# First attention walked in two halves of heads, with half of the value projection moved into its steps, and one reordering of VectorE in the mLSTM

### Which function is being tuned?

```python
q, k, v = split(x @ w_qkv)                 # 8 heads: q, k of 2 x 64, v of 128
q, k = rotary(q) * 64 ** -0.5, rotary(k)
for b in range(4):                         # blocks of 128 queries; keys 0 .. (b + 1) * 128
    p = softmax(where(mask, q_b @ k.T, NEG_INF))       # two score maps for each head
    o_b = (p[0] - lam * p[1]) @ v
y = (rms_norm(o, g_sub) * (1 - lam_init)) @ w_o
...
# mLSTM, for each head, forward and backward over time
w = exp(dlog - m_row);  s = (q @ k.T) * w
h = (s @ v) / max(abs(sum(s)), exp(-m_row))
```

### Which lines change?

Three parts. The attention goes through the heads 0 to 3 of all query blocks first, then 4 to 7. The last value group is no longer one group of the projection: token tile 0 is multiplied whole into PSUM bank 7 ahead of the attention, tile 1 around the scores of units 0 to 3, and tiles 2 and 3 in eight pieces of six matmuls, one in each odd step of the first 16; outputs of the units 0 to 16 share bank 6, and VectorE keeps an output (`keep_o`) at the head of its step, not at its end. ScalarE keeps the values of tiles 0 to 2, VectorE those of tile 3; weight splits move from steps 4 to 14 to steps 12 to 22, and the root of the first 24 sums comes one step later. In the mLSTM, VectorE weighs the even units ahead of the next mask.

```diff
+FIRST = [(b, 4 * half + h) for half in range(2) for b in range(TILES) for h in range(4)]
+LATE = U1 // 2
+def out_bank(u):
+    return 6 + u % 2 if u > LATE else 6
...
             peak(0)
             for k in range(U1 + 3):
+                if 3 <= k <= LATE + 3:
+                    keep_o(k - 3)
+                if k == LATE + 1:
+                    dve.wait_ge(w_used, used.add(DC // 2))
+                    run(dve.tensor_copy(vtok[:, 3, BANKF:D], ps[:, 7, :]), free)
                 if 1 <= k <= U1:
                     mix(k - 1)
                 if k + 1 < U1:
                     peak(k + 1)
-                if k == 2:
-                    dve.wait_ge(w_used, used.add(DC // 2))
-                    run(dve.tensor_copy(vtok[:, 0:2, BANKF:D], ps[:, 4:6, :]), free)
-                if k >= 3:
+                if k > LATE + 3:
                     keep_o(k - 3)
...
             for u in range(2 * MH + 1):
+                if u % 2 == 0 and u < 2 * MH:
+                    weigh(u)
                 if u + 1 < 2 * MH:
                     mask(u + 1)
-                if u < 2 * MH:
+                if u % 2:
                     weigh(u)
...
-            for g in range(6):
+            for g in range(5):
...
+            def late_values(t, u):
...
+                for c in range(2):
+                    k = 2 * u + c
+                    mm = three(ps[:, 7, :], xhi[:, k, tok], xlo[:, k, tok], whi[:, s, c, :], wlo[:, s, c, :], k == 0, k == DC - 1)
...
+            for u in range(4):
+                late_values(0, u)
+            pe.wait_ge(acc_free, 5)
+            scores(0)
+            scores(1)
+            late_values(1, 0)
+            late_values(1, 1)
+            scores(2)
+            late_values(1, 2)
+            scores(3)
+            late_values(1, 3)
...
             def values(u):
...
-                if u >= 2:
+                if u > LATE + 1:
                     pe.wait_ge(o_kept, u - 1)
+                elif u:
+                    pe.wait_ge(o_kept, u)
+                if u == LATE:
+                    pe.wait_ge(v_kept, 3)
+                    pe.wait_ge(acc_free, 6)
...
                 if 1 <= k <= U1:
                     turn_probs(k - 1)
+                if k < LATE and k % 2:
+                    late_values(2 + k // 8, k // 2 % 4)
...
                 if k >= 2:
                     values(k - 2)
```

More of the change, by code:

```diff
@@ L359, in build @@
         v_kept = sem("v_kept")
+        v_full = sem("v_full")
         orecip = sem("orecip")
@@ L710, in _, with keep_values @@
             act.activation(lams[:, 2:4], lams[:, 0:2], ACT.Exp).then_inc(lam_exp, 1)
+            def keep_values(t):
+                act.wait_ge(v_full, t + 1)
+                act.copy(vtok[:, t, BANKF:D], ps[:, 7, :]).then_inc(v_kept, 1)
             def exps(u):
-                nk = (u // HEADS + 1) * P
+                nk = (FIRST[u][0] + 1) * P
                 act.wait_ge(max_ready, u + 1)
@@ L726, in keep_turned_o @@
                                    ACT.Identity, scale=gsub[:, 1:2]).then_inc(oh_ready, 1)
+            keep_values(0)
             for u in range(4):
                 exps(u)
-            act.wait_ge(w_used, 24)
-            act.copy(vtok[:, 2:4, BANKF:D], ps[:, 6:8, :]).then_inc(v_kept, 1)
+            keep_values(1)
             for k in range(U1 + 4):
+                if k == 8:
+                    keep_values(2)
                 if 4 <= k < U1:
                     exps(k)
-                if k in (4, 6, 8, 10):
+                if k in (12, 14, 16, 18):
                     split()
-                if k == 12:
+                if k == 20:
                     act.wait_ge(rope_done, 4)
@@ L740, in _ @@
                     split(dst=wo_hi[0])
-                if k == 14:
+                if k == 22:
                     split(dst=wo_hi[1])
-                if k == U1:
+                if k == U1 + 1:
                     act.wait_ge(oms_ready, 1)
@@ L754, in _ @@
                     u = k - 4
-                    b, h = divmod(u, HEADS)
+                    b, h = FIRST[u]
                     act.wait_ge(o_kept, u + 1)
@@ L759, in _ @@
                     act.activation(osq[:, :], otok[:, b, h * P:(h + 1) * P], ACT.Square,
-                                   accum_out=oss[:, u:u + 1]).then_inc(o_sq, 1)
+                                   accum_out=oss[:, b * HEADS + h:b * HEADS + h + 1]).then_inc(o_sq, 1)
             keep_turned_o(0)
@@ L1032, in _ @@
             pool.wait_ge(orecip, 1)
-            pool.wait_ge(o_kept, 3 * HEADS)
+            pool.wait_ge(o_kept, U1 - 4)
             pool.tensor_tensor(*scaled_o(0, 4, 8), ALU.mult).then_inc(on_pool, 1)
@@ L1263, in keep_o @@
             def keep_o(u):
-                b, h = divmod(u, HEADS)
+                b, h = FIRST[u]
                 dve.wait_ge(o_full, u + 1)
-                run(dve.tensor_scalar(otok[:, b, h * P:(h + 1) * P], ps[:, 6 + u % 2, 0:P], rl[:, u, 0:1], None, ALU.mult), ok)
+                run(dve.tensor_scalar(otok[:, b, h * P:(h + 1) * P], ps[:, out_bank(u), 0:P], rl[:, u, 0:1], None, ALU.mult), ok)
             peak(0)
             for k in range(U1 + 3):
+                if 3 <= k <= LATE + 3:
[3 more added lines that the diff above has]
+                    run(dve.tensor_copy(vtok[:, 3, BANKF:D], ps[:, 7, :]), free)
                 if 1 <= k <= U1:
@@ L1273, in _ @@
                     peak(k + 1)
-                if k == 2:
-                    dve.wait_ge(w_used, used.add(DC // 2))
-                    run(dve.tensor_copy(vtok[:, 0:2, BANKF:D], ps[:, 4:6, :]), free)
-                if k >= 3:
+                if k > LATE + 3:
                     keep_o(k - 3)
-                if k == U1 - 1:
-                    dve.wait_ge(o_sq, 3 * HEADS)
+                if k == U1:
+                    dve.wait_ge(o_sq, U1 - 4)
                     run(dve.tensor_scalar(oss[:, 0:3 * HEADS], oss[:, 0:3 * HEADS], 1.0 / P, LN_EPS, ALU.mult, ALU.add), oms)
-                if k == U1:
+                if k == U1 + 1:
                     dve.wait_ge(osd_ready, 1)
@@ L1993, in _ @@
                     pe.wait_ge(acc_free, g - 1)
-                token_group(between=lambda u: turn_rotated(g - 1) if 1 <= g <= 4 and u == 1 else first_scores(u) if g == 5 else None)
+                token_group(between=lambda u: turn_rotated(g - 1) if g >= 1 and u == 1 else None)
                 free.add()
-            pe.wait_ge(acc_free, 6)
-            pe.wait_ge(v_kept, 1)
+            def late_values(t, u):
+                tok = slice(t * P, (t + 1) * P)
+                s = (pair.mod(RING) + u) % RING
+                if t == 0:
+                    pair_ready(u)
+                if u == 0:
+                    pe.wait_ge(v_kept, t) if t else pe.wait_ge(acc_free, 4)
+                for c in range(2):
+                    k = 2 * u + c
+                    mm = three(ps[:, 7, :], xhi[:, k, tok], xlo[:, k, tok], whi[:, s, c, :], wlo[:, s, c, :], k == 0, k == DC - 1)
+                if t < 3 and u == 3:
+                    mm.then_inc(v_full, 1)
+                if t == 3:
+                    mm.then_inc(w_used, 1)
+            for u in range(4):
[9 more added lines that the diff above has]
+            late_values(1, 3)
+            free.add()
             def turn_probs(u):
@@ L2003, in turn_probs @@
                     pe.wait_ge(at_ready, u - 1)
-                for j in range(u // HEADS + 1):
+                for j in range(FIRST[u][0] + 1):
                     mm = pe.transpose(ps[:, 4 + u % 2, j * P:(j + 1) * P], attn[:, u % 2, j * P:(j + 1) * P], ident[:, :])
@@ L2008, in values @@
             def values(u):
-                b, h = divmod(u, HEADS)
+                b, h = FIRST[u]
                 pe.wait_ge(at_ready, u + 1)
-                if u >= 2:
+                if u > LATE + 1:
                     pe.wait_ge(o_kept, u - 1)
+                elif u:
[3 more added lines that the diff above has]
+                    pe.wait_ge(acc_free, 6)
                 for j in range(b + 1):
-                    mm = pe.matmul(ps[:, 6 + u % 2, 0:P], attnT[:, u % 2, j * P:(j + 1) * P],
+                    mm = pe.matmul(ps[:, out_bank(u), 0:P], attnT[:, u % 2, j * P:(j + 1) * P],
                                    vtok[:, j, h * P:(h + 1) * P], start=(j == 0), stop=(j == b))
@@ L2022, in _ @@
                     turn_probs(k - 1)
+                if k < LATE and k % 2:
+                    late_values(2 + k // 8, k // 2 % 4)
+                    if k == LATE - 1:
+                        pair.add(DC // 2)
                 if k >= 2:
```

### Where does the old version spend its time?

How to read it: one execution, slowest core, us unless ns; L and a number is a source line. 1 busy time by engine, 2 the same in 40 slices (tenths; PEclk the granted TensorE clock), 3 DMA queues, 4 the chain that set the end, 5 groups by cost and what they waited for, 6 DMA issues and landing times.

```text
span 2214.8 us, 29293 instructions
## 1 busy us (share of the span) xinstructions
PE 1990.0 (90%) x10761; PEld 1429.0 (65%) x10762; DVE 674.5 (30%) x1112; ACT 585.2 (26%) x984; POOL 675.6 (31%) x382
## 2 busy tenths in 40 slices
PE   8997899999999999999999999997895898777774
PEld 6874688888888878888888776765684332222221
DVE  2348641111034235101003666543537010000002
ACT  2126423333212222333222223654421000000000
POOL 4422134444434452444443433331241011011100
PEclk9997999999999999999999999999897899999998
DMA  7411023233223342323223332220156899999996
GB/s 210 113 52 54 20 86 95 95 96 102 92 71 105 99 129 85 96 95 95 95 95 95 100 95 67 67 77 1 57 197 254 341 423 426 426 426 426 424 420 244
DMA packets 155408, 362.55 MB, mean 164 GB/s; under 512 B 16671, under 2 KB 88863, under 8 KB 130752
## 3 DMA queue, kind: packets, MB, share of 16 engines
q1 hardware_dynamic: 142880, 341.35, 41.7%
q10 hardware_dynamic: 7664, 11.71, 2.0%
q0 software_dynamic: 4784, 8.40, 1.0%
HBM read 355.64 MB, written 14.68 MB: 167 GB/s over the span
## 4 chain that ended last, share of the span: by engine, by line
PE 70%; DMA 16%; DVE 11%; issue 2%; ACT 1%; POOL 0%; SPq 0%; POOLq 0%; DVEq 0%; ACTq 0%
PE ps L1772 20%; PE ps L1774 20%; PE ps L1773 20%; DMA wpair<-l_expert 13%; PE ps L2296 5%; DMA xg<-x2d,nowi 2%; PE ps L2194 1%; DVE hres L1170 1%; DVE nmax L1250 1%; PE ps L2175 1%; DVE attn L1260 1%; DVE ratio L1257 1%; DVE hres L1165 1%; PE ps L2121 1%; PE ps L2132 0%
## 5 line engine op out<-in xcount | busy, mean ns | idle before, releaser
L1016 POOL TENSOR_TENSOR wlo<-wraw,whi 128x1024 fp32r<-128x1024 f32 (+2 forms) x244 | 570.8, 2344 | 928.7 <-ACT whi L651 928.1
L1772 PE MATMUL ps<-xhi,whi 128*128 128x512 f32 (+2 forms) x1196 | 461.6, 386 | 1.7 <-DVE v L1398 1.6
L1774 PE MATMUL ps<-xhi,wlo 128*128 128x512 f32 (+2 forms) x1196 | 459.0, 384 | 0.0
L1773 PE MATMUL ps<-xlo,whi 128*128 128x512 f32 (+2 forms) x1196 | 458.7, 383 | 0.0
L651 ACT CAST whi<-wraw 128x1024 fp32r<-128x1024 f32 (+2 forms) x244 | 245.9, 1014 | 608.7 <-PE ps L1774 571.2
L2296 PE MATMUL ps<-wpair,mx 128*32 128x512 f32 (+1 forms) x1920 | 223.2, 611 | 70.6 <-DMA wpair<-l_expert 69.4
L1772 PEld LDWEIGHTS ps<-xhi,whi 128*128 128x128 f32 x1196 | 225.2, 188 | 46.9 <-issue 2.4
L1774 PEld LDWEIGHTS ps<-xhi,wlo 128*128 128x128 f32 x1196 | 225.1, 188 | 43.5
L1773 PEld LDWEIGHTS ps<-xlo,whi 128*128 128x128 f32 x1196 | 225.2, 188 | 42.6
L2296 PEld LDWEIGHTS ps<-wpair,mx 128*32 128x32 f32 x1920 | 68.0, 112 | 224.5 <-issue 224.4
L1324 DVE TENSOR_TENSOR scr<-scr,ps 128x1024 f32<-128x1024 f32 x22 | 26.9, 1221 | 400.0 <-ACT scr L803 400.0
(11 more groups left out here) (383 smaller groups left out, 2362.3 us busy)
## 6 DMA issues: line engine op xcount, KB each, us to landing
wpair<-l_expert SPq DMA_DIRECT2D x180, 1024.0 KB, 26.0
wraw<-ffn_w_gate SPq DMA_DIRECT2D x88, 256.0 KB, 2.8
wraw<-ffn_w_up SPq DMA_DIRECT2D x88, 256.0 KB, 3.0
wraw<-ffn_w_down SPq DMA_DIRECT2D x44, 512.0 KB, 3.4
wraw<-w_in SPq DMA_DIRECT2D x36, 512.0 KB, 3.6
wraw<-attn_w_qkv SPq DMA_DIRECT2D x24, 512.0 KB, 8.7
wraw<-conv_w_in SPq DMA_DIRECT2D x96, 128.0 KB, 2.2
epair<-l_expert SPq DMA_DIRECT2D x12, 1024.0 KB, 16.9
```

Of the source, the lines that this page charges most:

```text
L1016: pool.tensor_tensor(l, wraw[:, s, :, 0:cols], h.bitcast(F32), ALU.subtract).then_inc(w_lo, 1)
L1772: pe.matmul(dst, ahi, bhi, start=start, stop=False)
L1773: pe.matmul(dst, ahi, blo, start=False, stop=False)
L1774: return pe.matmul(dst, alo, bhi, start=False, stop=stop)
```

### How long did it take before?

| what | before |
|---|---|
| median of 3 runs (lowest, highest) | 2218.88 us (2214.19, 2219.89) |
| profiled execution: its time, its span | 2216.64 us, 2214.8 us |
| busy share TensorE / VectorE / ScalarE / GpSimd | 90% / 30% / 26% / 31% |
| attention, 160 to 170 us: TensorE busy, VectorE busy, granted clock | 5.87 us, 9.06 us, 0.50 |
| attention, 170 to 180 us | 8.09 us, 8.93 us, 0.50 |
| attention, 190 to 200 us | 9.14 us, 8.50 us, 0.52 |
| attention, 210 to 220 us | 7.42 us, 9.01 us, 1.00 |
| last value group, 140 to 150 us | 10.00 us, 0.71 us, 1.00 |

### Did it help?

The edit hardly moved the run time (-0.24%).

| what | before | after |
|---|---|---|
| median of 20 runs (lowest, highest) | 2219.48 us (2214.19, 2228.96) | 2213.42 us (2209.01, 2219.94) |
| profiled execution's span | 2214.8 us | 2208.9 us |

The ratio is 0.9976, with a 95% interval of 0.9966 to 0.9985: the kernel became faster, by 5.3 us (0.0024 x 2219), somewhere between 3.3 and 7.5 us. About 11 us were forecast.

A forecast was written before the change was run, and what follows sets the result against it. VectorE was taken to bound the attention, and its order of mask and weighing to hold up TensorE in the mLSTM. From 2218.9 us, 1 us for the attention and 10 for the mLSTM gave about 2208 us, range 2199 to 2219.

The forecast's parts named there:

- the attention's term: Attention: an earlier start mostly given back by longer odd steps; 1 us gained, anywhere from 14 lost to 6 gained.
- The exchange of an earlier start for longer odd steps: Attention: steps begin about 10.9 us earlier, but eight pieces of 1.36 us in the chain give 10.9 us back.
- The start: Ahead of the attention's steps: 48 matmuls moved away start them 10.9 us earlier; a 1.5 us wait for copies goes.
- a denser TensorE: Attention: TensorE may lose less time at half clock than the 40 us of before; part of the 1 us gained.
- the 9 us busy in 10: Attention: VectorE is busy some 9 us of every 10, and TensorE waits for it.
- The mLSTM's term: mLSTM: weighing ahead of the mask saves 2.9 us at each of four even units, 11.6 us, of which 10 counted.
- ScalarE's exponentials: mLSTM: they may become the next limit, so 10 us of the 11.6 are counted.
- The side named for slower: First 16 attention steps: half clock makes pieces 2.7 us, losing 15 to 20 us: 2226 us; chance of slower 0.08.

### Why was the prediction wrong?

**The outcome's main cause.** The gain is the mLSTM's: with VectorE's new order there alone the kernel took 0.9944 of the time before (12.4 us less). The attention gives part of it back, since its value pieces lie in a chain: with each piece put behind the step's values, and no other edit, the whole kernel took 0.9928 instead of 0.9976, some 10 us less. A part of these 10 us is not the chain but where GpSimd's work happened to fall (below). Alone, the new attention took 1.0013 of the time before (0.9995 to 1.003), 2.9 us more.

**The step that failed: the attention's term.** It was put at 1 us gained; it costs about 3 us by the run alone and about 7 us by the difference between the whole change and the mLSTM's part. So the sum of 11 us shrank to 5.3 us, 2213.42 us where 2208 us were forecast. The exchange of an earlier start for longer odd steps came as forecast; the size was off, at four places, two of which the sum did not hold at all:

- *The start.* The steps were to begin 10.9 us earlier and to lose a wait of 1.5 us for the copies of the values. The mix of unit 2, with one piece of 1.36 us ahead of it, should then have come 11 us earlier; it came 8.4 us earlier (157.71 and 149.28 us). A wait for a copy is still there, now ScalarE's copy of tile 1 (TensorE's first piece waits for it until 146.32 us), and the first keeping waits for the first values.
- *The end was not in the sum.* With the heads in two halves, the sums of the first three query blocks are ready only after unit 27, so their root comes one step later. TensorE waited 1.90 us for it and then multiplied at half clock: from the mix of unit 30 to the first residual sum 32.06 us instead of 29.43, 2.6 us lost. With the root issued at its old step that stretch took 30.3 us: VectorE waited 1.35 us for the sums instead, so the first matmul behind came only 0.25 us sooner, but it ran at full clock. So 1.8 of the 2.6 us go with the root's later place, and some 0.9 us remain with the new order.
- *The clock gave nothing that a run shows.* The forecast counted a little for a denser TensorE. It did run at full clock from 160 to 180 us where it had 0.50 before. The chain through VectorE set the pace in both kernels, and from 190 to 220 us the granted clock was 0.62 to 0.83.
- *VectorE beside GpSimd was not in the sum.* The instruction `ratio` in each mix takes 0.22 us alone and up to 2.01 us beside a weight split of GpSimd. Over the 32 units this made 8.4 us before and 5.2 us after (estimates: the sum of its durations, 15.43 and 12.24 us, less 32 x 0.22), so a part of the 9 us busy in 10 that the forecast took for VectorE's pace was this. In the kernel after it struck in unit 15, with 2.01 us; TensorE then waited 3.12 us and ran at half clock, and units 15 and 16 took 11.8 us from mix to mix, against 7.3 us where the pieces were multiplied ahead of the steps. So about 3 us of the attention's loss are neither the piece nor the start (estimate: 4.5 us less one piece of 1.36). No run changed only where the splits stand, nor only the order of the heads.

**What held.** Each odd step grew by about the piece: units 9, 11 and 13 took 4.00, 4.23 and 4.48 us from mix to mix, against 2.75, 3.01 and 3.15 us where the pieces were multiplied ahead of the steps; that is 1.2 to 1.3 us for a piece of 1.36. Units 3, 5 and 7 grew by 0.9 to 1.1 us. Multiplying the pieces ahead of the steps left the whole time where it was (0.9979 against 0.9976). VectorE's wait for the values went from 0.3 to 18.1 us. The Trainium skill says in "PSUM — Partial Sum Buffer", section "Engine vs sequencer instructions", that VectorE's queue is strictly first in, first out and that matmuls start in program order; the trace agrees: the mix that was ready at its inputs stood behind the keeping, and the values behind the piece.

The mLSTM's term held as well: 10 us forecast, 9.1 us in the traces, 12.4 us (8.7 to 16.0) timed alone. Mask 3 no longer holds weigh 2 back, and the numerators of unit 2 follow their row after 1.00 us instead of 3.97 us. What took a part back was not ScalarE's exponentials but VectorE itself: ahead of the last unit TensorE now waits 5.33 us for its weighing. Some 2 us of this are again GpSimd's: in VectorE's unbroken run of work ahead of that weighing, an instruction that takes 0.17 us elsewhere (`ds`) took 2.21 us beside a weight split (estimate: the difference of the two).

**The side named for slower.** Half clock in the first 16 steps did not come in the trace of the kernel after, so that way was not taken. It can come: in the trace of the new attention alone one piece ran at half clock, and unit 5 took 4.93 us instead of 3.54.

### What carries over to other kernels?

Filling an engine's waits with moved work was nearly free here only behind the instruction that others wait for: the same six matmuls cost 0.9 to 1.3 us a step ahead of the values, and a few tenths at most behind them. So before moving work into a loop, follow the loop's chain from one engine to the next and mark the places where nobody waits. Where two engines work in program order, look for an instruction that waits for a late input while a ready one stands behind it: swapping mask and weigh needed no more work and gave the whole gain. And before reading an engine's busy share as its pace, look for single instructions far longer than their like.

### What did the runs show of the hardware?

**A small VectorE instruction beside GpSimd.** Timeline of the kernel after, unit 15:

```profile
193.04 2.34 POOL L1032 TENSOR_TENSOR wlo<-wraw,whi 128x1024 fp32r<-128x1024 f32 x1 [4.44 <-ACT whi L661]
193.18 0.17 DVE L1272 RECIPROCAL rl<-lsum 128x2 f32<-128x2 f32 x1
193.39 2.01 DVE L1273 SCALAR_TENSOR_TENSOR ratio<-lsum,lams,rl 128x1 f32<-128x1 f32 x1
...
196.23 1.11 PE L2043 MATMUL ps<-ident,attn 128*128 128x128 f32 x4 [3.12 <-DVE attn L1276]
```

The reciprocal took its usual 0.17 us beside GpSimd's split; `ratio`, 0.22 us in other steps, ended 0.02 us behind the split. The attention has six such cases before and four after, of 0.74 to 2.01 us, and each ended within 0.02 us of a split's end.

**The same wait, another clock.** In the first norm both kernels let TensorE wait 2.10 us for VectorE. Timeline and window of the kernel before:

```profile
298.92 0.65 PE L1789 MATMUL ps<-ident,hres 128*128 128x128 f32 x4 [2.10 <-DVE hres L1170]
```

```profile
300.00:310.00 10.00, 9.87 (x54) 8.67 (x53) 8.31 (x13) 1.66 (x4) 3.48 (x2) 1.00 0.48 155
```

and of the kernel after:

```profile
301.61 1.12 PE L1809 MATMUL ps<-ident,hres 128*128 128x128 f32 x4 [2.10 <-DVE hres L1186]
```

```profile
300.00:310.00 10.00, 8.39 (x35) 7.36 (x36) 7.56 (x11) 0.98 (x3) 6.13 (x3) 0.83 0.65 205
```

The granted clock stayed at 1.00 in one and was 0.83 in the other, where the next matmuls followed at 0.43 us instead of 0.23. Between stages that the change did not touch the two traces drift by a us or two either way: the last residual sum of the first block stood 5.8 us later after than before (1236.2 and 1242.0 us), the mLSTM's first row only 3.8 us (1514.26 and 1518.03 us). So a term of 3 us is not to be read from two traces alone. That dips of the clock make all of this drift is not shown.

**The table of the root.** The load took 1.28 us, and the root followed 1.30 us after its start. The Trainium skill gives about 1283 ns for the load in "ScalarE: Activation LUTs", section "What ACT_TABLE_LOAD costs", and the trace agrees with that; it adds about 1380 ns of draining for every switch, and there the trace differs: the 1.30 us from the load's start to the root leave no room for it.
